# Eleven GpSimd weight pieces moved from the attention to the first feed-forward block

### What does this kernel compute?

```python
h = rms_norm(x, norm_attn)
qa, ka, va, qb, kb, vb = project_heads(h, ...)          # one input projection, QK-norm, rotary
oa = band_attn_a(qa, ka, va, rel_table)                 # 8 heads, own chunk + 8 chunks back
ob = window_attn_b(qb, kb, vb, sinks)                   # 8 heads, 2 KV heads, own chunk + 2 back
x = x + concat([oa, ob]) @ w_out                        # d_model 1024
gate, up = split(rms_norm(x, norm_ffn) @ w_gate_up)     # d_ff 2816
y = silu(causal_conv3(gate)) * up
x = x + y @ w_down
```

### What was edited?

The last stage gets a range of pieces of its own: attend makes 31 pieces instead of 42 (68 to 98), combine makes 22 as before (now 99 to 120), and the last 11 (121 to 131, weights of the down projection, parts 4 and 5) stand in GpSimd's ffn program, one behind each of the gate/up groups 7 to 17 of block 0. They use two buffers that lie in the shared work area, where the kernel otherwise has three. The activation sums for block 1 stand behind group 18 instead of group 6; those for block 2 stay. SyncE waits for the stores of the 11 pieces before the first load of part 4 in block 0. Cut to its core (the count of buffers becomes `n_parts` in place of 3 throughout):

```diff
-        self.ld, self.st = ([m.sem(f"{n}{i}") for i in range(3)] for n in ("quads_ld", "w_st"))
+        self.n_parts = len(self.parts)
+        self.ld, self.st = ([m.sem(f"{n}{i}") for i in range(self.n_parts)] for n in ("quads_ld", "w_st"))
...
-        if at > 2:
-            self.nc.gpsimd.wait_ge(self.st[at % 3], 16 * (at // 3))
+        if at >= self.n_parts:
+            self.nc.gpsimd.wait_ge(self.st[at % self.n_parts], 16 * (at // self.n_parts))
...
-    def stored(self):
-        for i in range(3):
-            self.nc.gpsimd.wait_ge(self.st[i], 16 * len(range(i, self.count, 3)))
+    def stored(self, eng):
+        for i in range(self.n_parts):
+            eng.wait_ge(self.st[i], 16 * len(range(i, self.count, self.n_parts)))
...
-PREPARED = ((0, 68), (68, 110), (110, 132))
+PREPARED = ((0, 68), (68, 99), (99, 121), (121, 132))
...
+        self.quads = [self.work[:, i * KD * P:(i + 1) * KD * P].bitcast(F32R).rearrange("p (a q n) -> p a q n", a=2, q=4) for i in range(2)]
...
+    SUMS_AT = 18
...
+        prep = WeightSums(m, prep_range, w_quads, t_gu, t_dn, kept.quads)
+        late_part = min(a for kind, a, i, k in prep.list[prep_range[0]:] if kind == "dn")
...
+                if it["b"] == 0 and not gu and it["p"] == late_part and it["i"] == 0 and q == 6:
+                    prep.stored(sp)
...
-                    if b < LAST and n == HK + 2:
+                    if b == 0 and HK + 2 < n < SUMS_AT:
+                        if n == HK + 3:
+                            prep.begin()
+                        at_n = n - HK - 3
+                        for piece in range(prep.first + prep.count * at_n // (SUMS_AT - HK - 3), prep.first + prep.count * (at_n + 1) // (SUMS_AT - HK - 3)):
+                            prep.piece(piece)
+                    if b == 0 and n == SUMS_AT:
+                        prep.stored(pool)
+                    if b < LAST and n == (HK + 2 if b else SUMS_AT):
                         sums(b + 1)
                         pool.wait_ge(p_st, 16 * HK * (b + 1))
```

More of the change, by code:

```diff
@@ L115, in load @@
             return
-        if at > 2:
-            self.nc.gpsimd.wait_ge(self.st[at % 3], 16 * (at // 3))
-        self.nc.gpsimd.dma_start(self.parts[at % 3][:, 1].bitcast(F32), self.w_quads[n]).then_inc(self.ld[at % 3], 16)
+        if at >= self.n_parts:
+            self.nc.gpsimd.wait_ge(self.st[at % self.n_parts], 16 * (at // self.n_parts))
+        self.nc.gpsimd.dma_start(self.parts[at % self.n_parts][:, 1].bitcast(F32), self.w_quads[n]).then_inc(self.ld[at % self.n_parts], 16)
     def begin(self):
@@ L125, in piece @@
         pool, at = self.nc.gpsimd, n - self.first
-        hi, lo = (self.parts[at % 3][:, a] for a in range(2))
+        hi, lo = (self.parts[at % self.n_parts][:, a] for a in range(2))
         four = lo.bitcast(F32)
         t1, t2, t4 = four[:, 0, :], four[:, 2, :], four[:, 3, :]
-        pool.wait_ge(self.ld[at % 3], 16 * (at // 3 + 1))
+        pool.wait_ge(self.ld[at % self.n_parts], 16 * (at // self.n_parts + 1))
         pool.tensor_tensor(four[:, 0:2, :], four[:, 1:3, :], four[:, 0:2, :], ALU.subtract).then_inc(self.sum_ok, 1)
@@ L142, in piece @@
         joint = kind == "dn" and PART_SIZES[a] == 2
-        pool.dma_start(out[:, :, k] if joint else out[:, :, :, k, :].rearrange("q p h c -> p h q c"), self.parts[at % 3][:].bitcast(F32))\
-            .then_inc(self.st[at % 3], 16)
+        pool.dma_start(out[:, :, k] if joint else out[:, :, :, k, :].rearrange("q p h c -> p h q c"), self.parts[at % self.n_parts][:].bitcast(F32))\
+            .then_inc(self.st[at % self.n_parts], 16)
         self.load(n + 2)
-    def stored(self):
-        for i in range(3):
-            self.nc.gpsimd.wait_ge(self.st[i], 16 * len(range(i, self.count, 3)))
-PREPARED = ((0, 68), (68, 110), (110, 132))
+    def stored(self, eng):
+        for i in range(self.n_parts):
+            eng.wait_ge(self.st[i], 16 * len(range(i, self.count, self.n_parts)))
+PREPARED = ((0, 68), (68, 99), (99, 121), (121, 132))
 def project(nc, x_tiles, x_rows, w_in, gains, gains_rope, rope_rows, ident, rel, q_a, k_a, qk_b, v_all, rel_rows,
@@ L634, in _ @@
                 prep.piece(n)
-            prep.stored()
+            prep.stored(pool)
 def attend(nc, q_a, k_a, qk_b, v_all, ka_cache, kb_cache, va_cache, vb_cache, rel_rows, sinks, ident, oT,
@@ L1784, in ffn_schedule, with ffn @@
     return groups, products
-def ffn(nc, kept, h2T, h_sums, x1T, w_gu, w_dn, t_gu, t_dn, conv, state, yT, gate_prompt, gate_sample):
+def ffn(nc, kept, h2T, h_sums, x1T, w_gu, w_dn, t_gu, t_dn, conv, state, yT, gate_prompt, gate_sample, prep_range, w_quads):
     F_TILES = D_FF // P
@@ L2588, in encoder_step @@
         ffn(nc, kept, scratch["h2T"], h_sums, scratch["x1T"], a["w_gu"], a["w_dn"], t_gu, t_dn, a["conv"], a["state"],
-            a["yT"], a["gate_prompt"], a["gate_sample"])
+            a["yT"], a["gate_prompt"], a["gate_sample"], PREPARED[3], a["w_quads"])
 def kernel(**inputs):
```

### Where does the old version spend its time?

How to read it: one execution, slowest core, us unless ns; L and a number is a source line. 1 busy time by engine, 2 the same in 40 slices (tenths; PEclk the granted TensorE clock), 3 DMA queues, 4 the chain that set the end, 5 groups by cost and what they waited for, 6 DMA issues and landing times. The chain is left out here.

```text
span 2559.8 us, 46391 instructions
## 1 busy us (share of the span) xinstructions
PE 2427.8 (95%) x15365; PEld 2316.4 (90%) x15365; DVE 1727.1 (67%) x3780; ACT 1164.5 (45%) x2658; POOL 992.7 (39%) x1150
## 2 busy tenths in 40 slices
PE   6999999589999989998999999999999999999997
PEld 4888888489999979998899999989999998999997
DVE  7656665466766756767676666767666787676765
ACT  6232322377777653335434444543444454444433
POOL 2888888557878868831220000213000021000001
PEclk9999999789999999999999999999999999999999
DMA  8676776655666759889687666868766677666765
GB/s 260 211 222 208 219 220 194 165 142 156 187 172 166 187 155 347 293 317 336 216 294 220 215 209 221 298 233 310 224 214 216 217 268 271 213 214 214 221 207 179
DMA packets 318205, 577.88 MB, mean 226 GB/s; under 512 B 35490, under 2 KB 167826, under 8 KB 317890
## 3 DMA queue, kind: packets, MB, share of 16 engines
q1 hardware_dynamic: 274576, 424.24, 52.7%
q0 software_dynamic: 39872, 149.75, 18.3%
q10 hardware_dynamic: 3570, 1.52, 0.3%
HBM read 444.88 MB, written 132.10 MB: 225 GB/s over the span
## 5 line engine op out<-in xcount | busy, mean ns | idle before, releaser
L2195 PE MATMUL ffn_x<-carry_big 128*128 128x352 f32 x2508 | 458.5, 324 | 11.4 <-PEq L62 5.7
L2195 PEld LDWEIGHTS ffn_x<-carry_big 128*128 128x128 f32 x2508 | 411.1, 189 | 16.8 <-issue 13.1
L2195 PE MATMUL ffn_z<-ffn_h_hi_S,carry_big 128*128 128x352 f32 x1056 | 278.4, 326 | 20.1 <-DVE carry_big L2340 13.7
L316 PE MATMUL project_z<-project_w_hi,project_h_hi 128*128 128x512 f32 (+3 forms) x680 | 255.6, 376 | 20.5 <-DVE project_w_lo L489 16.3
L316 PE MATMUL project_z<-project_w_hi,project_h_lo 128*128 128x512 f32 (+3 forms) x680 | 252.0, 371 | 0.0
L316 PE MATMUL project_z<-project_w_lo,project_h_hi 128*128 128x512 f32 (+3 forms) x680 | 251.8, 370 | 0.0
L2094 POOL TENSOR_TENSOR carry_x<-carry_x,carry_work 128x352 f32<-128x352 f32 x48 | 52.1, 1086 | 503.9 <-DVE carry_work L2458 445.4
L2088 POOL DMA_DIRECT2D carry_work<-h_sums_scratch x8 | 4.4, 552 | 577.2 <-DVE ffn_y_lo_S L2362 572.8
L2340 DVE TENSOR_TENSOR carry_big<-carry_w_raw,carry_big 128x512 fp32r<-128x512 f32 (+2 forms) x413 | 224.1, 550 | 0.6 <-ACT carry_big L2276 0.4
L949 PE MATMUL attend_o<-attend_v,attend_prob_t 128*128 (+1 forms) x1680 | 213.6, 271 | 0.0
L949 PEld LDWEIGHTS attend_o<-attend_v,attend_prob_t 128*128 128x128 f32 x1680 | 211.6, 194 | 0.6
(11 more groups left out here) (264 smaller groups left out, 6498.9 us busy)
## 6 DMA issues: line engine op xcount, KB each, us to landing
carry_big<-t_gu_scratch SPq DMA_DIRECT2D x264, 512.0 KB, 4.1
carry_big<-t_dn_scratch SPq DMA_DIRECT2D x240, 256.0 KB, 3.3
carry_w_raw<-w_gu SPq DMA_DIRECT2D x198, 256.0 KB, 4.2
t_gu_scratch<-project_quads POOLq DMA_DIRECT2D x68, 512.0 KB, 4.5
carry_w_raw<-w_dn SPq DMA_DIRECT2D x180, 128.0 KB, 3.5
project_quads<-w_quads POOLq DMA_DIRECT2D x68, 256.0 KB, 4.2
carry_w_raw<-w_o SPq DMA_DIRECT2D x24, 512.0 KB, 5.9
t_dn_scratch<-attend_quads POOLq DMA_DIRECT2D x22, 512.0 KB, 4.4
```

The costliest lines, as they stand in the source:

```text
L316: last = nc.tensor.matmul(z[c][0:w, 0:width], h[:, k, 0:w], ww[:, k, first:first + width], start=(k == 0 and h is hi and ww is w_hi), stop ...
L2195: mm = nc.tensor.matmul(bank[:, 0:SUB], weights(c)[:, wp, k, :], (hi, lo)[a][name][:, 1 if short else k, :], start=first and k == 0 and (w ...
```

### What were the times without the change?

| what | value |
|---|---|
| median of 3 runs | 2562.65 us (2561.45 to 2565.75) |
| span of the profiled execution | 2559.8 us |
| PE busy | 2427.8 us, 95% |
| DVE busy | 1727.1 us, 67% |
| ACT busy | 1164.5 us, 45% |
| POOL busy | 992.7 us, 39% |
| DMA | 577.88 MB, 226 GB/s over the span |

### What happened to the run time?

Change in run time: +0.31%.

The kernel after takes 2570.54 us (median of 20 runs, 2563.43 to 2577.85), the kernel before 2561.27 us (20 runs, 2553.71 to 2571.46). The ratio is 1.0031 with a 95% interval of 1.0022 to 1.0041: slower by 0.31%, or 7.9 us (the interval is 5.6 to 10.5 us; the two medians lie 9.3 us apart). The profiled execution took 2571.65 us, and its span is 2569.8 us, 10.0 us longer than the span of the profiled execution before; so the two traces show a difference at the upper end of that interval.

The account below looks back on a forecast made before the run. TensorE was taken to bound both places, attend and block 0 of the ffn. From 2562.65 us, minus 1 us gained in attend, plus 3 us contention in the ffn, came about 2564.5 us, range 2557 to 2572 us.

Parts of the forecast that it names:

- attend would give back next to nothing: In attend, 11 of 42 pieces fewer frees GpSimd, which nothing on the path waits for; 1 us counted as gain.
- the pieces would not spread over groups 7 to 17: In ffn block 0, the pieces start near 1256 us and run one after the other, about 78 us for eleven.
- no new wait would arise: Sums follow some 80 us later, over 200 us before block 1 wants them; SyncE's wait comes long after the last store.
- a piece takes 7.1 us: Pace read in combine: 63 instructions in 64 us are nine pieces of seven, 7.1 us each.
- the term of 3 us: In ffn block 0, contention over 78 us of pieces costs 3 us, near what the sums cost.
- more DMA traffic in combine: In combine, with GpSimd at 57 of 64 us and more DMA traffic, TensorE lost nothing.
- The way named as the strongest to a slower kernel: VectorE's weight splits and the weight loads fall behind during all pieces, 3.1 us in 20: 12 us, giving 2573.5 us.

### Why the prediction named the right cost and sized it too small

The main cause of the measured 7.9 us (ratio 1.0031, 1.0022 to 1.0041) is GpSimd's arithmetic on the eleven pieces, run beside VectorE in the feed-forward's first block: it lengthens the VectorE operations that read two tiles in SBUF, among them the splits of the weights into a high and a low part, for which TensorE waits (9.5 us between 1262 and 1450 us, 3.1 us before). With the arithmetic of the pieces alone added there, without transfers, the kernel took 2570.13 us against 2560.78 us, a ratio of 1.0034 (1.0022 to 1.0047); with their transfers alone the ratio was 0.9995 (0.9984 to 1.0006), and VectorE's splits kept their length.

The forecast was 2564.5 us, 2 us above the kernel before, in a range of 2557 to 2572 us, with no change as the likeliest outcome. The time, 2570.54 us, lies in the range, near its end; it is there by the width of the range and not by the sum, which had 2 us where 7.9 us were measured. The outcome was slower by little but clear of the noise, and slower had a chance of 0.27. Point by point:

- That attend would give back next to nothing (1 us was counted) was right, and the measured value is nil to within about 2 us: with the eleven pieces left out of attend and made nowhere at all the kernel took 2561.63 us against 2560.78 us, ratio 1.0000 (0.9991 to 1.0009). TensorE was busy 63.5 of 64 us there, and what it waited for ScalarE did not shrink: 14.0 us in all before and 14.3 us after.
- That the pieces would not spread over groups 7 to 17 but start where the sums started and run one after the other was right: they run from 1266 to 1381 us, and the sums follow them. (The start was put near 1256 us; in the trace before, the sums start at 1264.7 us.) In the kernel before with only the sums put behind group 18, the sums still ran from 1263 to 1320 us, because nothing in GpSimd's program holds them back.
- That no new wait would arise was right, with less room than was said: the last sum was on its way to DRAM at 1437 us, some 120 us later than before and not 80, and ScalarE takes up block 1's activations at 1625 us, so some 190 us were left and not more than 200. No wait of TensorE between 1330 and 1450 us ends with a transfer.
- That a piece takes 7.1 us was wrong: that pace came from combine (the output projection), where the pieces have three buffers. With two, each load waits for the store just issued, and a piece takes 10.3 us. That did not make the cost: the arithmetic alone, back to back, cost as much as the whole change.
- The step that failed is the size of the contention, the term of 3 us. It was set near what the sums cost, since in combine TensorE lost nothing beside a busier GpSimd. Combine is no measure for this: VectorE's splits of the weights were long there too (1484 ns in the mean beside the pieces, 1220 ns behind them), but in the stretch that was read TensorE did not wait for them (busy 64.00 of 64 us), so they cost nothing. Nor was there more DMA traffic in combine, as was said: it was 293 GB/s there and 284 to 297 GB/s beside the sums. The sums were a measure, but their cost was carried over as it stood. Beside them TensorE lost about 4 us (busy 80.96 of 85 us), 3.1 us of it waiting for splits, for 4.6 + 4.6 + 4.1 + 4.0 = 17.3 us of GpSimd's operations in the trace before; and the pieces hold 15.8 + 8.5 + 7.9 + 6.5 + 6.3 = 45.0 us of operations in the trace after. Scaled by those, 3.1 to 4 us become about 8 to 10 us, near what was measured; this is an estimate made after the result.
- The way named as the strongest to a slower kernel, VectorE's splits and the weight loads falling behind during all of the pieces (12 us, 2573.5 us), was the one that came true, in its half about the splits and at a lower price. Between 1262 and 1450 us TensorE waited 9.5 us for them against 3.1 us before, 6.4 us more, and the longest wait brought 1.7 us at the lower clock. The half about the weight loads was wrong: with the transfers alone, at 308 GB/s, no wait of TensorE in that time ended with a transfer.

The Trainium skill, "SBUF — State Buffer", section "Who interferes with whom", says that a VectorE instruction with two SBUF inputs contends with a GpSimd instruction that reads SBUF, and that one with at most one SBUF input does not, outside the modes that use two ports. The traces agree: 518 to 892 ns for the split of two SBUF tiles, 519 to 517 ns for an addition of the same size with one operand from PSUM. A short VectorE operation that reads one SBUF tile lengthened too (0.16 to 0.47 us); whether it runs in one of those modes, no run here shows. The first half of this covers copies on GpSimd too, since a copy reads SBUF as a subtraction does; the narrower theory that only subtractions count went against it and fell: with copies in place of the arithmetic the kernel took 2570.93 us against 2560.97 us, ratio 1.0037 (1.0023 to 1.0050).

The size is known only to a few us: 7.9 us by the ratio, 9.3 us between the medians and 10.0 us between the two profiled spans all lie inside the interval of 5.6 to 10.5 us. What stays open is whether pieces held back to one for each group would cost less. That was not tried.

### What carries over to other kernels?

Work moved to an idle engine is priced by what that engine does to its neighbours where it lands: count the busy time of its operations, look for the VectorE operations beside them that read two SBUF tiles, and ask whether the bottleneck engine waits for those. A stage where the same work ran free is a measure only if the bottleneck waits for the same thing there. That the bottleneck does not wait for an engine does not settle what that engine's work costs. In attend TensorE waits 0.7 us for GpSimd in all, and taking eleven pieces away from it gave nothing (ratio 1.0000); in the feed-forward TensorE never waits for GpSimd, and there the same work cost 7.9 us by way of VectorE.

### What did the runs show of the hardware?

- While GpSimd copied in SBUF without a pause, VectorE's operations on two SBUF tiles took up to about 0.41 us longer (0.52 to 0.93 us for 352 elements, 0.68 to 1.09 us for 512), and those with a PSUM operand took their usual 0.51 us. Beside the subtractions the low parts of 128x352 took 0.91 us in the mean. Copies, which read one operand, cost the kernel what the pieces' five operations did (ratios 1.0037 and 1.0034).
- A short VectorE operation on one SBUF tile (two columns) lengthened too: 0.16 us each before, 0.47 us in the mean after. So operations on two tiles are not the only ones that were held up.
- Transfers at 308 GB/s and a DMA share of 0.92 over 85 us did not hold up TensorE's weights, and VectorE's splits kept their 685 and 518 ns beside them.
- One wait of 2.90 us was followed by some 3.4 us at the lower clock level, worth 1.7 us more.
